# Cached FoX and stick values in four row quarters, NSA cached values within the keys, rotary step by a shuffle

### What is the reference?

```python
def rope(x, pos):
    half = ROT_DIM // 2                                  # 8 of 64
    inv = ROPE_THETA ** (-jnp.arange(half, dtype=jnp.float32) / half)
    ang = pos.astype(jnp.float32)[:, None] * inv[None, :]
    cos = jnp.cos(ang)[:, None, :]
    sin = jnp.sin(ang)[:, None, :]
    xr = x[..., :ROT_DIM].astype(jnp.float32)
    x1, x2 = xr[..., :half], xr[..., half:]
    rot = jnp.concatenate([x1 * cos - x2 * sin, x2 * cos + x1 * sin], axis=-1)
    return jnp.concatenate([rot.astype(x.dtype), x[..., ROT_DIM:]], axis=-1)

def nsa_attend(q, pos_q, gates, ck, cv, kvb, k_win, v_win, pos_win):
    ...
    p_s = masked_softmax(jnp.einsum('btghd,bgtkd->bghtk', qg, k_s).astype(jnp.float32) * scale, s_mask)
    o_s = jnp.einsum('bghtk,bgtkd->btghd', p_s, v_s.astype(jnp.float32))
    ...
    p_w = masked_softmax(jnp.einsum('btghd,bsgd->bghts', qg, k_win).astype(jnp.float32) * scale, w_mask)
    o_w = jnp.einsum('bghts,bsgd->btghd', p_w, v_win.astype(jnp.float32))
    g = gates.reshape(B, T, NSA_GROUPS, NSA_HPG, 3)
    o = g[..., 0:1] * o_c + g[..., 1:2] * o_s + g[..., 2:3] * o_w

def stick_breaking(q, k, v, pos_q, pos_k):
    z = jnp.einsum('bthd,bshd->bhts', q, k).astype(jnp.float32) * (HEAD_DIM ** -0.5)
    mask = pos_k[None, :] < pos_q[:, None]
    log_keep = jnp.where(mask, jax.nn.log_sigmoid(-z), 0.0)
    after = lax.cumsum(log_keep, axis=3, reverse=True) - log_keep
    w = jnp.where(mask, jnp.exp(jax.nn.log_sigmoid(z) + after), 0.0)
    o = jnp.einsum('bhts,bshd->bthd', w, v.astype(jnp.float32))

def forgetting_attn(q, k, v, cum_q, cum_k, pos_q, pos_k):
    s = (jnp.einsum('bthd,bshd->bhts', q, k).astype(jnp.float32) * (HEAD_DIM ** -0.5)
         + jnp.swapaxes(cum_q, 1, 2)[:, :, :, None] - jnp.swapaxes(cum_k, 1, 2)[:, :, None, :])
    p = masked_softmax(s, pos_k[None, :] <= pos_q[:, None])
    o = jnp.einsum('bhts,bshd->bthd', p, v.astype(jnp.float32))

# each of 2 layers: norm, project, the three mixers over 512 prompt tokens and over
# 8 sample tokens (each with 1,024 cached positions), merge, w_out, SwiGLU
```

### What does the change do?

- The rotary step: the two permutation matmuls go. VectorE makes the product with the cosine into a scratch row, moves features between partner partitions with a stream shuffle, multiplies by a sine table that holds the signs, and adds.
- `value_s` keeps FoX and stick alone: four streams (FoX pages 0 to 3, FoX pages 4 to 7, stick pages 0 to 3, stick pages 4 to 7), each into its own quarter of the PSUM rows. A sequence's four units are all there when its first part begins, and VectorE adds up a whole bank with one operation.
- Selected and window values move into `value_n`: four steps, spread over the second half of the key steps, each for two sequences, with four streams of 128 columns into one bank; one copy takes the bank out after the fourth. Two window sequences share one unit. `so` folds the quarters together.
- The units of selected and window values are loaded among the key units: two selected units and one window unit follow the keys of each of the sequences 3 to 6.
- ScalarE's queue issues the stick values of sequences 2 to 7, a sequence ahead.

```diff
--- before.py
+++ after.py
@@ -47,8 +47,8 @@
 NATK = tuple(t for t in NAT if t not in NATV)
 
 CONST, _c = {}, 0
-for _n, _w in (("ident", P), ("rot", P), ("upper", P), ("ones", 7 * P), ("later", P), ("nupper", P),
-               ("nones", P), ("cos", T), ("sin", T), ("group", 64), ("row8", 8), ("row4", 8), ("mine", 8),
+for _n, _w in (("ident", P), ("upper", P), ("ones", 7 * P), ("later", P), ("nupper", P),
+               ("nones", P), ("cos", T), ("sin", T), ("group", 64), ("row8", 8), ("row4", 8), ("mine", 8), ("pick", 32),
                ("blk", NBLK - 2), ("fold", 28), ("cmp01", TT * 32),
                ("mcausal", P), ("mstrict", P), ("mcmp", TT * 32), ("onehot", 4 * P)):
     CONST[_n] = (_c, _w)
@@ -66,16 +66,16 @@
 
 UNITS = ([("cmp", b, h) for b in range(NS) for h in range(2)] + [("selk", b + 4 * i, 0) for b in range(4) for i in range(2)]
          + [("wink", b + 4 * i, 0) for b in range(4) for i in range(2)]
-         + [(k, b, h) for b in range(NS) for h in range(2) for k in ("fxk", "sbk")]
-         + [u for b in range(NS) for u in [("selv", b, 0)] + [(k, b, h) for h in range(2) for k in ("fxv", "sbv")] + [("winv", b, 0)]])
+         + [u for b in range(NS) for u in [(k, b, h) for h in range(2) for k in ("fxk", "sbk")]
+            + ([("selv", 2 * b - 6, 0), ("selv", 2 * b - 5, 0), ("winv", b - 3, 0)] if 3 <= b < 7 else [])]
+         + [(k, b, h) for b in range(NS) for h in range(2) for k in ("fxv", "sbv")])
 NU = len(UNITS)
 USLOTS, OWN_SLOTS = 8, 6
-NKU = UNITS.index(("selv", 0, 0))
 KSTEPS = {"cmp": 2, "selk": 2, "wink": 1, "fxk": 2, "sbk": 2}
 UT = (4, 5, 6, 7, 12, 13, 14, 15)
 NMG, NOUT = 6, 2
 NG = 2 * (NMG + NOUT) + NF
-ACT_CHAIN, DVE_CHAIN = 12, 88
+ACT_CHAIN, DVE_CHAIN = 12, 95
 PAIRS = [("nsa", t) for t in range(4)] + [("fox", 0), ("fox", 1)]
 
 SOFT = [(p, br) for p in range(4) for br in ("cmp", "sel", "win")] + [(4, "fox"), (5, "fox")]
@@ -145,6 +145,8 @@
             dec += [("turn_s", TURN_OF[("p_cmp",), 0]), ("turn_s", TURN_OF[("p_sel",), 0])]
         if i == WIN_END + 5:
             dec += [("turn_s", TURN_OF[("p_win",), 0])]
+        if i in range(WIN_END + 9, WIN_END + 16, 2):
+            dec.append(("value_n", (i - WIN_END - 9) // 2))
         early = 1 if i == WIN_END + 1 else len(turns) // 2
         dec += [("turn_s", TURN_OF[u, j]) for u, j, s in turns[:early]]
         if i:
@@ -208,12 +210,15 @@
 
 
 def u_dmas(u):
-    return {"cmp": 4, "selk": 8, "selv": 8, "wink": 1, "winv": 1}.get(u[0], 4)
+    return {"cmp": 4, "selk": 8, "selv": 8, "wink": 1, "winv": 2}.get(u[0], 4)
 
 
 def proj_bank(i):
 
     return 2 * ((i + (i > WINV)) % 2)
+
+
+PARTNER = [c + 8 if c < 8 else c - 8 if c < 16 else c for c in range(32)]
 
 
 def layer_counts():
...
@@ -596,7 +600,8 @@
                     c0 = 0 if kind == "wink" else P
                     free()
                     w = A["state_nsa_win_kv"].rearrange("l b (j p) t h d -> (l b) p j (t h d)", p=P)
-                    dma(slot[:, 0:512].rearrange("p (j c) -> p j c", j=4), w[l * NS + b][:, :, c0:c0 + P]).then_inc(sem, 16)
+                    for k, c in enumerate((b,) if kind == "wink" else (2 * b, 2 * b + 1)):
+                        dma(slot[:, 512 * k:512 * (k + 1)].rearrange("p (j c) -> p j c", j=4), w[l * NS + c][:, :, c0:c0 + P]).then_inc(sem, 16)
                 else:
                     name, c0, cols = {"cmp": ("cache_nsa_cmp_kv", 0, 256), "selk": ("cache_nsa_sel_kv", 0, 128),
                                       "selv": ("cache_nsa_sel_kv", 128, 128), "fxk": ("cache_fox_kv", 0, 256),
@@ -628,7 +633,7 @@
                 for n in range(RING + 3, BEHIND):
                     load_chunk(l, n)
                 for n in range(OWN_SLOTS, NU):
-                    if UNITS[n][0] != "sbv" or UNITS[n][1] == 0:
+                    if UNITS[n][0] != "sbv" or UNITS[n][1] <= 1:
                         load_unit(l, n)
                 for n in range(BEHIND, NCH):
                     load_chunk(l, n)
...
@@ -686,15 +691,6 @@
                 last.then_inc(sems["cum_ps"], 1)
 
             def project(l):
-                def post(i):
-                    pe.wait_ge(sems["proj_ev"], at(pe, "proj_ev", l, i + 1))
-                    if i in ROPE:
-                        r = ROPE.index(i)
-                        if r >= 1:
-                            pe.wait_ge(sems["rope_done"], at(pe, "rope_done", l, r))
-                        mm(ps[:, 4, 0:H2], rot, PT[:, i, 0:H2], start=True, stop=True)
-                        mm(ps[:, 5, 0:H2], rot, PT[:, i, H2:T], start=True, stop=True).then_inc(sems["rot_ps"], 1)
-
                 def nat(i):
                     if i not in NAT:
                         return
@@ -717,7 +713,6 @@
                     for k in range(KD if i >= 2 else 0):
                         if i == WINV + 1 and k == KD - 1:
 
-                            pe.wait_ge(sems["rope_done"], at(pe, "rope_done", l, ROPE.index(WINK) + 1))
                             pe.wait_ge(sems["gate_moved"], at(pe, "gate_moved", l, 1))
                         mm(ps[:, bank, 0:H2], w[:, k, j * P:(j + 1) * P], hT[:, k, 0:H2], start=k == 0, stop=k == KD - 1)
                         last = mm(ps[:, bank + 1, 0:H2], w[:, k, j * P:(j + 1) * P], hT[:, k, H2:T], start=k == 0, stop=k == KD - 1)
@@ -745,11 +740,9 @@
                         for t in range(TT):
                             mm(ps[:, 5, 264 + 28 * t:292 + 28 * t], gateT[:, t * P:(t + 1) * P], C("fold"), start=True, stop=True)
                         mm(ps[0:NS, 4, 264:292], gateT[:, SEQ:T], C("fold"), start=True, stop=True).then_inc(sems["gate_ps"], 1)
-                    if i >= 1:
-                        post(i - 1)
                     if i >= 2:
                         nat(i - 2)
-                post(NT - 1)
+                pe.wait_ge(sems["proj_ev"], at(pe, "proj_ev", l, NT))
                 cumulate(l)
                 nat(NT - 2)
                 nat(NT - 1)
@@ -1048,6 +1041,7 @@
             def zs(l, part):
 
                 if part == 1:
+                    pe.wait_ge(sems["acc_n"], at(pe, "acc_n", l, 1))
                     pe.wait_ge(sems["s_ev"], at(pe, "s_ev", l, 4))
                     apart(pe)
                     for j in range(NPG):
@@ -1060,12 +1054,27 @@
                         last = mm(ps[:, 5, 0:(NPG - k) * 32], C("nones"), zsp[:, k * 32:256], start=False, stop=True, skip_group_check=True)
                     last.then_inc(sems["zc_ps"], 1)
 
-            def value_s(l, b, h):
+            def value_n(l, n):
+
+                if n == 0:
+                    pe.wait_ge(sems["kt_ev"], at(pe, "kt_ev", l, CMPT + TURN_OF[("p_win",), 0] + 1))
+                sel = [unit_in(pe, l, ("selv", 2 * n + i, 0)).rearrange("p (j c) -> p j c", j=8) for i in range(2)]
+                win = unit_in(pe, l, ("winv", n, 0)).rearrange("p (i j c) -> p i j c", i=2, j=4)
+                half_b = slice(32 * (n // 2), 32 * (n // 2) + 32)
+                for j in range(6):
+                    for s in range(4):
+                        to = ps[32 * s:32 * (s + 1), 7, n * P:(n + 1) * P]
+                        k = 4 * (s % 2) + j if j < 4 else 2 * (s % 2) + j - 4
+                        p, v = (PTs[:, k, half_b], sel[s // 2][:, k, :]) if j < 4 else (PTw[:, k, half_b], win[:, s // 2, k, :])
+                        last = mm(to, p, v, start=n == 0 and j == 0, stop=True, skip_group_check=True)
+                last.then_inc(sems["v_nsa"], 1)
+
+            def value_s(l, b, part):
 
 
 
                 sk = dict(stop=True, skip_group_check=True)
-                if (b, h) == (0, 0):
+                if (b, part) == (0, 0):
                     pe.wait_ge(sems["kt_ev"], at(pe, "kt_ev", l, CMPT + len(TURNS)))
                     pe.wait_ge(sems["z_w"], at(pe, "z_w", l, 1))
                     mm(ps[:, 6, 0:64], vnew[:, 0, :], DM[:, 0:64], start=True, **sk)
@@ -1075,23 +1084,18 @@
                     for f in range(2):
                         mm(ps[:, 6, 64 + f * 16:64 + (f + 1) * 16], vnew[:, 4 + f, :],
                            DM[:, 128:160].rearrange("a (b h) -> a b h", h=4)[:, :, 2 * f:2 * f + 2], start=False, **sk)
-                nsa = ("winv", b, 0) if h else ("selv", b, 0)
-                sn = unit_in(pe, l, nsa).rearrange("p (j c) -> p j c", j=8)
-                sf = unit_in(pe, l, ("fxv", b, h)).rearrange("p (j c) -> p j c", j=4)
-                sb_ = unit_in(pe, l, ("sbv", b, h)).rearrange("p (j c) -> p j c", j=4)
+                cached = [unit_in(pe, l, (k, b, h)).rearrange("p (j c) -> p j c", j=4) for k in ("fxv", "sbv") for h in range(2)]
                 bank = ps[:, 4 + 3 * (b % 2), :]
-                if h == 0 and b >= 2:
+                if part == 0 and b >= 2:
                     pe.wait_ge(sems["acc_up"], at(pe, "acc_up", l, b - 1))
-                half_b = slice(32 * (b // 4), 32 * (b // 4) + 32)
-                pn, rows, each = (PTw, slice(32, 64), 1) if h else (PTs, slice(0, 32), 2)
-                for j in range(4):
```

(102 more changed lines are left out.)

### Where does the old version spend its time?

One profiled execution on the slowest core, in us unless ns is written; L12 is line 12 of the kernel. 1 busy time (PEld: TensorE's weight loads), 2 busy tenths in 40 slices (PEclk: granted clock), 3 DMA queues, 4 the chain that ended last, 5 costly groups with the idle time before them and its releaser, 6 DMA issues.

```text
span 2654.7 us, 43260 instructions
## 1 busy us (share of the span) xinstructions
PE 2432.7 (92%) x13319; PEld 1916.0 (72%) x13319; DVE 944.7 (36%) x1929; ACT 527.6 (20%) x1338; POOL 653.5 (25%) x588
## 2 busy tenths in 40 slices
PE   7998788778999999999999988877799999999997
PEld 5887444445888788888888764444468888888886
DVE  4106565321233532323231356652123254223423
ACT  1013222223222111110001232232322221111100
POOL 0000122121223434433300002212113243334331
PEclk9999898788999999999999998988899999999999
DMA  4444444172321323312335334434522213222220
GB/s 147 179 111 121 120 123 137 40 220 74 96 91 69 96 64 95 96 45 87 108 114 151 103 107 122 135 93 137 154 85 74 95 64 95 79 81 86 66 88 33
DMA packets 268843, 270.93 MB, mean 102 GB/s; under 512 B 29210, under 2 KB 228114, under 8 KB 268354
## 3 DMA queue, kind: packets, MB, share of 16 engines
q1 hardware_dynamic: 235186, 243.26, 29.4%
q10 hardware_dynamic: 33424, 24.79, 3.1%
HBM read 258.38 MB, written 17.97 MB: 104 GB/s over the span
## 4 chain that ended last, share of the span: by engine, by line
PE 82%; DVE 7%; issue 4%; ACT 2%; DMA 1%; SPq 1%; ACTq 1%; POOL 1%; DVEq 0%; POOLq 0%
PE ps L1125 35%; PE ps L1251 9%; PE ps L643 6%; PE ps L722 5%; PE ps L723 5%; PE ps L835 2%; PE ps L883 2%; PE ps L1020 2%; PE ps L791 2%; PE ps L944 2%; PE ps L678 1%; PE ps L677 1%; PE ps L729 1%; DVE arena L1828 1%; PE ps L904 1%
## 5 line engine op out<-in xcount | busy, mean ns | idle before, releaser
L1125 PE MATMUL ps<-hT,ring 128*128 128x260 f32 x1344 | 306.6, 386 | 5.6 <-DVE hT L1748 5.6
L1125 PEld LDWEIGHTS ps<-hT,ring 128*128 128x128 f32 x1344 | 257.3, 192 | 46.3 <-DVE hT L1748 6.5
L1638 POOL TENSOR_SCALAR ring<-ring,rr,gnat 128x31 f32<-128x31 f32 (+2 forms) x192 | 101.0, 535 | 501.6 <-DVE rr L1876 258.9
L1125 PE MATMUL ps<-hT,units 128*128 128x260 f32 x928 | 213.2, 382 | 0.0
L1125 PEld LDWEIGHTS ps<-hT,units 128*128 128x128 f32 x928 | 176.3, 190 | 27.1
L722 PE MATMUL ps<-hT,ring 128*128 128x260 f32 x640 | 192.6, 382 | 0.0
L723 PE MATMUL ps<-hT,ring 128*128 128x260 f32 x640 | 192.5, 382 | 0.0
L643 PE MATMUL ps<-cst,ring 128*128 128x128 f32 (+1 forms) x704 | 132.4, 305 | 60.1 <-POOL ring L1638 22.6
L643 PEld LDWEIGHTS ps<-cst,ring 128*128 128x128 f32 (+1 forms) x704 | 82.0, 148 | 111.9 <-issue 54.7
L1125 PE MATMUL ps<-arena,units 128*128 128x260 f32 x704 | 158.1, 383 | 0.4 <-DVE arena L2127 0.4
L1125 PEld LDWEIGHTS ps<-arena,units 128*128 128x128 f32 x704 | 133.6, 190 | 21.6 <-issue 1.2
(11 more groups left out here) (343 smaller groups left out, 4399.9 us busy)
## 6 DMA issues: line engine op xcount, KB each, us to landing
ring<-in_w_in SPq DMA_DIRECT2D x22, 2048.0 KB, 7.9
units<-in_cache_fox_kv SPq DMA_DIRECT2D x192, 128.0 KB, 2.3
ring<-in_w_ffn_gate SPq DMA_DIRECT2D x22, 1024.0 KB, 5.2
ring<-in_w_ffn_up SPq DMA_DIRECT2D x22, 1024.0 KB, 7.7
ring<-in_w_ffn_down SPq DMA_DIRECT2D x16, 1408.0 KB, 6.4
units<-in_cache_sb_kv SPq DMA_DIRECT2D x112, 128.0 KB, 2.2
units<-in_cache_nsa_cmp_kv SPq DMA_DIRECT2D x96, 128.0 KB, 2.7
units<-in_cache_nsa_sel_kv SPq DMA_DIRECT2D x192, 64.0 KB, 2.0
```

The source lines that it names most:

```text
L1125: last = mm(ps[:, bank, 0:H2], w[:, k, :], a[:, k, :], start=first and k == 0, stop=True, skip_group_check=True)
L1638: last = nc.gpsimd.tensor_scalar(p, p, one, gnat[:, i, c:c + 1], ALU.mult, ALU.mult)
```

### How long did it take before?

| | |
|---|---|
| median of 3 runs | 2655.43 us (2650.64 to 2660.32) |
| the profiled execution | 2656.45 us, span 2654.7 us, mean granted clock 0.954 |
| TensorE matmul busy | 2432.7 us, 92% |
| VectorE busy | 944.7 us, 36% |
| ScalarE / GpSimd busy | 527.6 us, 20% / 653.5 us, 25% |
| moved by DMA | 270.93 MB, mean 102 GB/s |
| share of the chain that ended last | TensorE 82%, VectorE 7%, issue 4%, Sync's queue 1%, DMA 1% |

### What did the forecast say?

The prediction took TensorE, 92% busy, to bound the kernel. It summed 12 (rotary) + 52 (value part) - 56 (Sync queue in the keys) = 8 us less, so 2648 us, range 2612 to 2684.

### Did it help?

The kernel now needs 1.3% more time.

The changed kernel takes 2688.24 us, the median of four runs (2685.80 to 2696.33); the kernel before took 2653.03 us beside it. The ratio is 1.0128, with a 95% interval of 1.0095 to 1.0161: slower by 35 us (1.3%), where 8 us less was forecast.

A forecast was written before the change was run, and what follows sets the result against it.

The forecast's parts named there:

- 12 us won by the rotary shuffle: Rotary step: 28 product pairs of 0.44 us leave TensorE, 12 us less; no wait expected from the added VectorE operation.
- 52 us won in the value part: Value part: fewer TensorE rounds and most DMA waits gone, eight tenths taken as real plus issue gaps, 26 us a layer.
- 56 us lost because the Sync queue falls behind in the keys: Keys: added units delay the Sync queue, TensorE starves 32 us a layer, partly absorbed, leaving 26 to 30.
- other side: Keys cost the full 32 us a layer plus lower clock, value part returns only 15: 2683 us; slower given 0.36.

### Why was the prediction wrong?

The forecast was 2648 us, from three terms: 12 us won by the rotary shuffle, 52 us won in the value part, 56 us lost because the Sync queue falls behind in the keys. The time was 2688 us. Two terms came out in the right size and one, the value part, did not.

**The main cause of the slowdown: the queue's issues, placed ahead of the late keys.** The change loads 12 units of selected and window values between the keys of sequences 3 to 7. The Sync queue issued without a stop there already, at 14.6 us for each sequence, while TensorE used one in 15.4. With the new units it needs 26.9 us, and TensorE waited 24.7 us for units in the last key steps of layer 1, and as long in layer 2. The key part grew from 179.2 to 206.6 us and from 178.6 to 205.0 us, 53.8 us together; 56 were forecast. Two runs, read together, show that it is this. With each selected-value unit brought by one transfer of the same 512 KB, in place of eight, the kernel took 2642.9 us, and the key parts 182.5 and 182.0 us, at a higher data rate (156 GB/s against 138); the bytes were as many, though from other pages. With the same transfers and products, but all after the last key, it took 2640.9 us. So the bytes and the products among the keys cost little of it, about 3 us a layer.

The size of this term was right, its make-up only in part. The forecast booked it all as starving. In the key part TensorE was idle 14.4 us longer in layer 1 and 12.3 in layer 2, since part of the 24.7 us stands where it waited for other engines before; and it was busy 12.9 and 13.7 us longer. With the single transfers, TensorE was busy 156.2 us in layer 1's key part at a clock of 0.92; in the changed kernel, with the same products, 163.0 us at 0.88. So about 7 us of a layer's loss are the lower clock, a price that the forecast put only on its other side.

The Trainium skill, in "Perfetto Trace Analysis", section 'What "DMA-bound" means', names the issuing engine's sequencer as a bound of its own, to be seen as a solid track of DMA slices. The trace agrees: from 384 us to the end of the keys the Sync track has no wait. The page's remedy is large descriptors. Here the rows stayed at 512 bytes and fewer transfers were enough, so by this measurement a lower count of issued transfers will do.

**The rotary step was right.** Twenty-eight pairs of products at 0.44 us were to give 12 us; alone on the kernel before, the shuffle gave 13.5 us (ratio 0.9949, 0.9932 to 0.9967), and the stretches up to the compression are 6.9 and 6.3 us shorter in the changed kernel. VectorE has one operation more for each rotated tile, and the traces show no engine that waits for it.

**The step that failed: 52 us won in the value part.** The forecast took the TensorE rounds that fall away (14 to 17 us a layer) and the DMA waits (9.9 us in layer 1), kept eight tenths, and came with some gaps to 26 us a layer. Eight tenths of these two are at most 21.5 us; no row gave a price for the gaps. The 9.9 us were read too high as well: they add the idle time of TensorE's weight loads to that of its products, which alone waited 6.4 us. Both savings are real all the same. The rounds took 34.5 us of TensorE in layer 1 and take 20.3 now, and the DMA waits fell from 6.4 to 2.7 us. But the value part became shorter by only 6.8 us in layer 1 and by 4.8 us in layer 2, 11.6 us in all. Even that is not clear of what the same code does from one profile to the next: with the rotary shuffle alone and every round kept, the two value parts took 112.0 and 106.9 us, where the kernel before had 113.3 and 111.4 and the changed one has 106.5 and 106.6. Had it given 52, the sum would have been right within a few microseconds.

The rounds do not set the length of that stretch. With every second round left out of the kernel before, the same saving of rounds without the new order of loads, the time was the same within 7 us (2654.2 us against 2656.6, ratio 0.9992, 0.9973 to 1.0010), where eight tenths of 14 to 17 us a layer would be 22 to 27. With every second FoX and stick round left out of the changed kernel, it was the same again (2688.8 against 2688.2). That much is shown. What holds the stretch in their place is read from the traces and was not taken apart: these rounds stand between the steps of the prompt's softmax and stick attention, which go from TensorE to ScalarE, VectorE and GpSimd and back, and between the loads of the stick values. Four of TensorE's waits for the other engines in layer 1's value part, first in the kernel before and then in the changed one (us in total, times, longest):

```profile
PE ps L915 <- DVE ring L1899: 9.8, 2, 5.0
PE ps L835 <- ACT ring L1467: 4.6, 2, 2.7
PE ps L643 <- POOL ring L1635: 0.8, 1, 0.8
PE ps L930 <- ACT ring L1499: 0.8, 1, 0.8
```

```profile
PE ps L908 <- DVE ring L1902: 11.5, 2, 5.8
PE ps L828 <- ACT ring L1468: 8.0, 2, 4.2
PE ps L648 <- POOL ring L1636: 3.2, 3, 1.5
PE ps L923 <- ACT ring L1500: 2.1, 2, 1.7
```

Line for line these are the same waits: 16.0 us before, 24.8 after. When a product between two steps of the chain goes, the wait for the next step grows. The stick value units are on the path too, and both runs with half of the rounds left out kept all of them. In the chain that ended last, within layer 1's value part of the changed kernel, ScalarE's queue has 8.3% for its page numbers and transfers, and two of its three longest pieces are landings of the units that it issued:

```profile
560.84 3.79 DMA units<-in_cache_sb_kv
575.34 4.79 DMA ring<-in_cache_sb_kv
```

In the kernel before with half of its rounds left out, ScalarE's queue and the landing of stick values make up at least 20.6% of that chain in layer 1.

The second thief is the clock. TensorE had more idle time, and the granted clock of the stretch went from 0.84 to 0.81 in layer 1 and from 0.90 to 0.80 in layer 2, so the products that stayed took longer. The prompt's products of probabilities and values in layer 2's value part, before and after (busy us, mean ns):

```profile
L883 PE MATMUL ps<-ring,vnat 128*64 128x512 f32 (+3 forms) x48 | 8.6, 509 | 0.9 <-DVE ring L1894 0.9
```

```profile
L876 PE MATMUL ps<-ring,vnat 128*64 128x512 f32 (+3 forms) x48 | 11.7, 652 | 0.9 <-DVE ring L1897 0.9
```

The account of layer 1, from the first value to the fold: 14.2 us fewer of rounds, 2.4 us more of other products, 4.8 us more of idle time, 7.1 us less in all by the lengths (115.6 to 108.5). Of layer 2: 14.5 fewer, 6.7 and 2.8 more, 5.0 us less (113.5 to 108.5). The Trainium skill, in "TensorE: Matmul & The Clock Gate", section "HAM oscillation", says that pauses of TensorE in a kernel bring its clock down to the lower level. The trace agrees in direction: 0.80 to 0.81 here, with 32 us of idle time in 108, and 1.00 in the dense FFN part with 6 us in 504.

**The other side, as the forecast put it,** was the full lag of the queue with a lower clock, and a value part held by ScalarE and VectorE that gives back 15 us a layer, 2683 us. It named other engines as what holds the value part, and lower clock in the keys, of which the traces point to the first and show the second, and still valued the value part at 30 us, where 11.6 were found. Its 70 us for the keys were 16 too many, these 30 were 18 too many, and the two errors cancel: that its sum comes within 5 us of the measured time is luck.

**What stays open.** Whether the prompt's chain or the loads of the stick values set the length of the value part was not separated; no run left out either. ScalarE's transfers are a part of it: with them moved to the Sync queue the value parts were 6.5 and 3.6 us shorter in the trace, TensorE's waits for ScalarE's exponential fell from 8.0 to 2.4 us in layer 1 and its waits for stick values rose from 2.7 to 9.0. But the time stayed at 2688.3 us, and why other stretches took most of the gain back is told in part only, by the clock in layer 1's FFN part (0.99 against 1.00, 2.8 us). Why the clock in the key part was 0.96 with all the loads behind the keys, where the kernel before had 0.92, is not known either.

### What carries over to other kernels?

Before loads are moved forward, count the issues of the queue in the stretch that takes them, and not the bytes: a queue that issues without a stop beside an engine that uses its data at the same pace has no room, however low the DMA share is (here 0.5). A stretch in which TensorE is three quarters busy, between waits for other engines, may owe nothing to the products that a change saves; leave half of them out in a run before you value their saving. When two large terms of opposite sign decide a forecast, the one to test is the one that rests on busy time alone.

### What did the runs show of the hardware?

- An issue on the Sync queue costs no more for 512 KB than for 64 KB: 0.38 us for one transfer of 512 KB, 0.54 us for each of four of 128 KB (2.15 us), and 0.58 to 0.69 us for each of the transfers of 64 KB, their page number's preparation included. From the start of one unit's issue to the start of the next, the single transfer took 0.67 us, four of 128 KB took 2.5 to 2.7 and eight of 64 KB 4.9 to 5.8.
- Four streams of 256 columns into four quarters of the PSUM rows repeat every 0.22 us, as fast as FoX, stick and NSA values side by side did before.
- Work taken from TensorE in a stretch with waits can lower its granted clock enough to slow the rest: 0.84, 0.81, 0.78 with 34.5, 20.3 and 11.7 us of rounds in the same stretch, and the same other products took 53.9, 56.3 and 60.3 us.
